# Delta layer: the order of the matmuls of one chunk, by array shape

## The diff under test

In `values` all eight products of the inverse and v are issued first and then, after the wait for w, all eight products of w and S. In `outputs` all eight products of S and q come first, ahead of the wait for `b_V`; then, for four heads at a time, the in-tile products and the new part of the state, as before. Each group still adds up in the same place of PSUM; only the first matmul into a bank carries the start flag. `b_u` is increased behind `b_gt` and again behind `b_Uv`, so that `old_weights` waits for the first alone and `values` for the second; DVE waits for its own `b_Uv` before it overwrites what that reads.

```
 def old_weights(i):
-    pe.wait_ge(b_u, i + 1)
+    pe.wait_ge(b_u, 2 * i + 1)
...
 def values(i, n):
     r = rows_of(i)[n]
+    pe.wait_ge(b_u, 2 * i + 2)
+    for h in range(HB_):
+        nc.tensor.matmul(both(0, P)[r, h, :], b_Uv[r, h, :], b_vt[r, i % 2, h, :], start=(h % 4 == 0), stop=False)
     pe.wait_ge(b_wc, i + 1)
     for hb in range(2):
         c = 4 * i + 2 * n + hb
         if c >= 2:
             pe.wait_ge(b_s, c - 1)
         for h in range(4 * hb, 4 * hb + 4):
-            out = both(0, P)[r, h, :]
-            nc.tensor.matmul(out, b_Uv[r, h, :], b_vt[r, i % 2, h, :], start=True, stop=False)
-            last = nc.tensor.matmul(out, b_wn[:, h, r], b_S[:, h, :], start=False, stop=True)
+            last = nc.tensor.matmul(both(0, P)[r, h, :], b_wn[:, h, r], b_S[:, h, :], start=False, stop=(h % 4 == 3))
         last.then_inc(b_vn, 1)
...
 def outputs(i, n):
     r = rows_of(i)[n]
-    pe.wait_ge(b_vnc, 4 * i + 2 * n + 2)
-    pe.wait_ge(b_kv, i + 1)
     if 2 * i + n >= 1:
         pe.wait_ge(b_oc, 2 * i + n)
+    for h in range(HB_):
+        nc.tensor.matmul(misc[3][:, h * CHUNK:(h + 1) * CHUNK], b_S[:, h, :], b_eg[:, i % 2, h, r], start=(h == 0), stop=False)
+    pe.wait_ge(b_kv, i + 1)
     for hb in range(2):
+        pe.wait_ge(b_vnc, 4 * i + 2 * n + hb + 1)
         for h in range(4 * hb, 4 * hb + 4):
-            out = misc[3][:, h * CHUNK:(h + 1) * CHUNK]
-            nc.tensor.matmul(out, b_S[:, h, :], b_eg[:, i % 2, h, r], start=True, stop=False)
-            nc.tensor.matmul(out, b_V[r, h, :], b_e2[r, i % 2, h, :], start=False, stop=True)
+            nc.tensor.matmul(misc[3][:, h * CHUNK:(h + 1) * CHUNK], b_V[r, h, :], b_e2[r, i % 2, h, :], start=False, stop=(h == HB_ - 1))
         for h in range(4 * hb, 4 * hb + 4):
             last = nc.tensor.matmul(both(1, P)[:, h, :], b_kd[r, i % 2, h, :], b_V[r, h, :], start=True, stop=True)
         last.then_inc(b_ob, 1)
...
 def first_level(i):
     dve.wait_ge(b_zp, lev(i, 0) + 1)
+    if i >= 1:
+        dve.wait_ge(b_u, 2 * i)
...
 def scaled(i):
-    nc.vector.tensor_tensor(b_gt[0:w, :, 0:wd], U, per(b_be, i, wd), ALU.mult)
+    nc.vector.tensor_tensor(b_gt[0:w, :, 0:wd], U, per(b_be, i, wd), ALU.mult).then_inc(b_u, 1)
     nc.vector.tensor_tensor(b_Uv[0:w, :, 0:wd], U, per(b_bv, i, wd), ALU.mult).then_inc(b_u, 1)
...
 dve.wait_ge(b_wc, QT + 1)
+dve.wait_ge(b_u, 2 * (QT + 1))
```

## The program it belongs to

```
u = einsum('bhncs,bhnse->bhnce', Tm, v * beta)
w = einsum('bhncs,bhnsd->bhncd', Tm, k * beta * exp(G))
attn = einsum('bhncd,bhnsd->bhncs', q, k) * dec
def step(S, xs):                       # one chunk after the other
    v_new = u_i - w_i @ S
    o_i = qe_i @ S + attn_i @ v_new
    S = S * dl_i + kd_i^T @ v_new      # state, 128 x 128 for each head
    return S, o_i
```

## Where the time went without the edit

| | |
|---|---|
| median of 3 runs | 3223.58 us (3214.03 to 3229.64) |
| profiled execution, its own time | 3220.44 us |
| its span in the trace | 3218.6 us |
| PE busy (share of the span) | 3019.4 us (94%) |
| DVE, ACT, POOL busy | 1403.1, 933.9, 616.6 us |
| mean granted clock of TensorE | 0.926 of full speed |

### Its profile

One profiled execution on the slowest core, in us unless ns is written; L12 is line 12 of the kernel. 1 busy time (PEld: TensorE's weight loads), 2 busy tenths in 40 slices (PEclk: granted clock), 3 DMA queues, 4 the chain that ended last, 5 costly groups with the idle time before them and its releaser, 6 DMA issues.

```text
span 3218.6 us, 55286 instructions
## 1 busy us (share of the span) xinstructions
PE 3019.4 (94%) x24181; PEld 2832.1 (88%) x24181; DVE 1403.1 (44%) x1904; ACT 933.9 (29%) x1634; POOL 616.6 (19%) x518
## 2 busy tenths in 40 slices
PE   7998799999999899999999993999999988899998
PEld 6996599999999777768999993999999983899998
DVE  4552443334675322243433347443356542443332
ACT  5554222222334211112322221222225542322222
POOL 0001141123210111002321142322140002322213
PEclk9998799999999866668999995999999988999999
DMA  3236333343323000212333330443332246234332
GB/s 106 74 89 187 109 99 125 124 131 115 95 75 82 2 1 1 54 53 60 119 120 124 122 113 24 130 128 125 120 124 64 83 133 193 61 120 127 123 125 98
DMA packets 440935, 318.48 MB, mean 99 GB/s; under 512 B 17181, under 2 KB 427470, under 8 KB 438359
## 3 DMA queue, kind: packets, MB, share of 16 engines
q1 hardware_dynamic: 430967, 277.19, 28.4%
q0 software_dynamic: 9728, 37.75, 3.7%
HBM read 299.62 MB, written 71.68 MB: 115 GB/s over the span
## 4 chain that ended last, share of the span: by engine, by line
PE 86%; DVE 6%; ACT 3%; issue 2%; DMA 2%; SPq 1%; POOL 0%; ACTq 0%; DVEq 0%; POOLq 0%
PE acc L210 66%; PE acc L939 2%; PE misc L926 1%; PE misc L1677 1%; PE misc L1678 1%; PE misc L883 1%; PE acc L1665 1%; PE misc L1628 1%; PE acc L1664 1%; PE misc L1639 1%; PE misc L1526 1%; PE acc L1680 1%; DMA s_kv<-cache_a_kv 1%; ACT a_sw L1063 1%; PE misc L829 1%
## 5 line engine op out<-in xcount | busy, mean ns | idle before, releaser
L210 PE MATMUL acc<-act_hi,w_hi 128*128 128x272 f32 x3856 | 814.7, 293 | 22.0 <-DVE act_lo L260 14.2
L210 PE MATMUL acc<-act_lo,w_hi 128*128 128x272 f32 x3856 | 800.4, 289 | 0.0
L210 PE MATMUL acc<-act_hi,w_lo 128*128 128x272 f32 x3856 | 800.1, 289 | 0.0
L195 DVE TENSOR_TENSOR w_lo<-w_raw,w_hi 128x1024 fp32r<-128x1024 f32 (+1 forms) x367 | 583.2, 1589 | 314.1 <-ACT w_hi L188 312.6
L210 PEld LDWEIGHTS acc<-act_hi,w_hi 128*128 128x128 f32 x3856 | 605.9, 189 | 29.3 <-issue 14.5
L210 PEld LDWEIGHTS acc<-act_lo,w_hi 128*128 128x128 f32 x3856 | 607.5, 189 | 0.0
L210 PEld LDWEIGHTS acc<-act_hi,w_lo 128*128 128x128 f32 x3856 | 607.0, 189 | 0.0
L188 ACT ACTIVATE w_hi<-w_raw 128x1024 fp32r<-128x1024 f32 (+1 forms) x367 | 388.0, 1057 | 737.5 <-PE acc L210 675.5
L210 PE MATMUL acc<-h_hi,w_hi 128*128 128x272 f32 x2048 | 425.5, 289 | 0.0
L210 PE MATMUL acc<-h_lo,w_hi 128*128 128x272 f32 x2048 | 422.4, 287 | 0.0
L210 PE MATMUL acc<-h_hi,w_lo 128*128 128x272 f32 x2048 | 421.9, 287 | 0.0
(11 more groups left out here) (361 smaller groups left out, 2738.2 us busy)
## 6 DMA issues: line engine op xcount, KB each, us to landing
w_raw<-mlp_w SPq DMA_DIRECT2D x256, 512.0 KB, 3.9
new_a_kv_s<-cache_a_kv SPq DMA_DIRECT2D x128, 381.0 KB, 4.5
s_kv<-cache_a_kv POOLq DMA_DIRECT2D x40, 768.0 KB, 6.1
w_raw<-a_w_in SPq DMA_DIRECT2D x54, 512.0 KB, 4.1
w_raw<-b_w_in SPq DMA_DIRECT2D x32, 512.0 KB, 4.1
w_raw<-a_w_out SPq DMA_DIRECT2D x16, 576.0 KB, 4.0
s_kv<-cache_a_kv POOLq DMA_DIRECT2D x32, 192.0 KB, 4.0
new_a_kv_s<-cache_a_kv SPq DMA_DIRECT2D x16, 372.0 KB, 4.6
```

The source lines that it names most:

```text
L195: nc.vector.tensor_tensor(w_lo[:, t.slot, 0:t.kt, :], w_raw[:, t.raw, 0:t.kt, :], w_hi[:, t.slot, 0:t.kt, :].bitcast(F32), ALU.subtract).t ...
L210: last = nc.tensor.matmul(acc[:, t.first % 2, s, 0:HALF], w[:, t.slot, k, :], a[:, k, s * HALF:(s + 1) * HALF], start=(k == 0 and i == 0), ...
```

## Expected

PE was taken to bound the stage, partly at 1.2 GHz. Fewer shape changes (34.5 us) and early L1652 (6.2) gave 41 us at today's clock; with more high clock 64, so 3223.6 - 64 = 3159 us, range 3130 to 3185.

## Measured

Change in run time: -2.6%.

The changed kernel takes 3139.28 us (median of 4 runs, 3138.47 to 3147.63) against 3224.12 before: a ratio of 0.9743, 95% interval 0.9724 to 0.9763, some 85 us less. The forecast was 3159, within 3130 to 3185. The profiled execution took 3138.51 us; its span fell by 81.9 us, from 3218.6 to 3136.7. Nearly all of that lies where the change is: from the first L1652 to the first matmul of the sample part it takes 209.7 us, and took 291.1.

A forecast was written before the change was run, and what follows sets the result against it.

The forecast's parts named there:

- the forecast's own 3143 to 3174: Whole kernel: the part of the range belonging to the main forecast of 3159 us, given a chance of 0.47.
- the case of the clock held high: Rival: clock high from the middle of `values(i,0)` to each block's end; 93 us saved, 3131; chance 0.25.
- the price of a change: `values` and `outputs`: each array-shape change costs PE 0.166 us at low clock, 0.124 at high; 34.5 us saved.
- the clock: Delta-layer stage: PE gets more high clock after grouping, raising the saving from 41 us to 64.
- The bound: Delta-layer stage: PE sets the end, busy 71 of 76.4 us per tile, and stays last after the change.
- The number of changes: `values` and `outputs`: 14 fewer shape changes in each of 8 + 8 calls, 224 in all.
- the 40 that the prediction worked out beside it: Same shape changes priced by the Trainium skill's 0.183 us cold and 0.166 warm: 40 us in place of 34.5.
- Weight loads in the new runs: Grouped runs: loads stay hidden though heads share rows; rival, not hidden: 33 us saved, 3190, chance 0.03.
- half an exposed load: Unhidden-load rival in `values`: half of 0.115 us added per instruction, so a matmul costs 0.54 us low, 0.27 high.
- The early L1652: Joints between tiles: L1652 waits for `b_gt` alone and starts earlier, 3 x 1.68 + 1.14 = 6.2 us saved.
- What brings the clock: Delta-layer stage: the clock rises after runs of one shape, so a rise was expected inside `values(i,0)`.
- Carried to the end in full?: After the stage: nothing changes there and the whole gain is carried to the end.

The follow-up runs named there:

- e4: Changed kernel with the pairs shifted by one head, so shapes alternate but no PSUM place is written twice in a row: 3201.5 us against 3229.5 before.
- e5: Kernel before, in its old order, with the inverse products of `values` on all 128 rows, giving one shape and another output: 3175.8 us against 3228.4.
- e2: Kernel before with only `outputs` grouped by shape and `b_u` counted twice; `values` still alternates: 3168.7 us against 3229.5.
- e8: Changed kernel; first `values`: w times S of chunk 0, then both chunks' inverse products side by side; second: w times S alone: 3119.5 us against 3227.2 before.
- e3: Kernel before with only `b_u` counted twice; `values` and `outputs` alternate as before: 3213.4 us against 3229.5.
- e7: Changed kernel with the inverse products of both chunks issued side by side in the first `values`: 3118.7 us against 3228.4 of the kernel before.
- e6: Changed kernel with the two runs of `values` swapped, w times S ahead of the inverse products: 3119.7 us against 3228.4 of the kernel before.

## Review

### Why the prediction was right, and what it mis-sized

The direction held, and so did the mechanism: each change of shape has its price, and the clock gives back more on top; what the prediction took to bring the clock did not hold. 85 us were saved where 64 were forecast; the time, 3139, is in the range, but just outside the forecast's own 3143 to 3174, on the side of the case of the clock held high, 3131. Both terms of the forecast that count, the price of a change and the clock, came out larger than summed.

- **The bound.** PE set the end before and does after; no idle time of PE appeared in front of L1666 or L1679, so neither the copy of v_new nor the state update became the last to arrive.
- **The number of changes and their price.** 14 fewer in each of 16 calls: e4 has the full price with the places apart, e5 none of it with the shape alone altered. The price itself was taken too low, 0.166 and 0.124 us where e5 gives 0.19 and 0.14. The slip is in the runs that were read as free of changes: the 3.60 and 1.89 us of L1720 reach to the start of a matmul of another shape, so each holds one change. 8 x 0.427 is 3.42 us, and the 0.18 up to 3.60 is that change. At the clock that each place had before, 161 x 0.189 + 63 x 0.142 make 39 us in place of 34.5, close to the 40 that the prediction worked out beside it and set aside. For the same reason calls in one shape came out a little below their sums: `values` at the low clock 7.15 us (7.2 to 7.5), at the high one 3.73 (4.0); `outputs` 5.70 at the high one (5.9) and 10.7 at the low one in e2 (11.3). The Trainium skill (TensorEngine Tiling (Array Packing), Key Properties) says that a change of tiling mode drains the engine and that another tile alone does not. The runs agree with both: 0.61 against 0.43 us in e4 and e5, and in e8 32 instructions that alternate between two tiles of one shape in 1.80 us.
- **Weight loads in the new runs.** All heads of a run use the same rows, and a load was hidden nevertheless: 3.55 us for 16 instructions of L1659 are 0.222 each, with the change at the run's end counted in; inside the run they start 0.213 apart, which is what 128 columns alone take, and with half an exposed load it would be 0.27. The Trainium skill's rule that a load overlaps only where the row group differs (TensorE: Matmul & The Clock Gate, The mechanism) does not hold for these; the same section also lets a load into the background weight buffer be pulled ahead, which the runs don't contradict.
- **The early L1652.** 6.2 us forecast for four joints; the idle time ahead of L1652 fell by 6.1 us in these four and by 0.3 in the fifth. The timeline of DVE and PE there, with `b_Uv` beside the matmuls and no longer ahead of them (the row of PE ends with the window):
```profile
1106.14 0.69 DVE L2139 TENSOR_TENSOR b_gt<-b_U,b_be 128x512 f32<-128x512 f32 x1
...
1106.75 1.76 DVE L2140 TENSOR_TENSOR b_Uv<-b_U,b_bv 128x512 f32<-128x512 f32 x1
...
1106.89 1.33 PE L1652 MATMUL misc<-b_gt,b_kt 64*128 64x64 f32 x10 [1.51 <-DVE b_gt L2139]
```
- **The clock, the larger of the two terms mis-sized.** The prediction had it lost in the last quarter of every `outputs` and won back in `below`: 7.2 us a call, 35.3 a block. Measured: `outputs(i,0)` never lost it in the first three tiles (5.70 each) and `outputs(i,1)` in two of three, late (6.8, 5.7, 6.7); blocks of 31.7, 28.8 and 31.7. In the other direction `values(i,0)` got no rise of its own in these tiles; it came in the L1628 behind it. That `values(i,0)` cost what was summed even so, 7.15 against 7.2, is luck: the sum had a rise inside the call and too high a price for a matmul. The last `outputs` stayed at the low clock as forecast (10.8 against 11.3). Taking 39 us for the changes and 6.2 for the joints off the 81.9 of span leaves some 36 us to the clock, where 23 were allowed for.
- **What brings the clock.** The prediction took the rise to follow runs of one shape. That is not what the runs show: L1652, L1628 and L1659, each of one shape, are 9 us without a rise in the changed kernel, and e2, e3 and e4 each have a tile in which it rises among alternating matmuls. Shown is that with fewer changes this stage has more of the high clock, 0.88 in place of 0.68 in the tile above; which activity brings it stays open.
- **Carried to the end in full?** Not quite: the sample part behind the stage is 3.7 us longer, with more of its runs at the low clock than before. The chain of waits of the changed kernel has these two among them (start, length, what):
```profile
1335.72 3.35 PE acc L1721 x16
...
1345.71 3.57 PE misc L1743 x4
```
  At the high clock they take 1.89 and 1.80. Why the clock falls there was not tested.

What stays open is why the clock rises and falls where it does, and with it why e8 gains nothing over e7: which tile has which clock differs from kernel to kernel, and no run here fixes the clock.

### What to carry to other kernels

Read small matmuls by their starts, at each of the two clock levels, and compare a mixed sequence with a run of one shape: where alternation shows a surplus, group by shape. Measure the run of one shape between starts inside it: a length up to the next row has a change in it. Here the clock gave back nearly as much again (36 us beside 39), so price such a change at both levels and put the difference into the range. Once grouped, try beginning the stage with the run that uses all rows of the array, or putting two half-height runs side by side: either was worth another 24 us here.

### What the runs showed of the hardware that was not expected

- In the first three tiles the clock rose in or right behind the first run of `values` that uses all 128 rows, and not in the 3.6 us of L1659 on 64 rows, though PE was as busy in both: swapping the two (e6) moved the rise forward by a run. It is no rule: in the changed kernel's last tile two runs on 128 rows stay at the low clock from end to end (timeline of PE after):
```profile
1296.37 3.67 PE L1666 MATMUL acc<-b_S,w_raw 128*64 128x128 f32 x16
...
1304.16 3.67 PE L1674 MATMUL misc<-b_eg,b_S 128*128 128x64 f32 x16
```
- A change of array shape costs PE 0.19 us at the low clock and 0.14 at the high one (e5 against before), 44 and 65% of what a float32 matmul of 128 moving columns takes. Adding to the place that the matmul just ahead wrote costs nothing that can be seen: 0.427 us a matmul with it in e5, and 0.213 an instruction, the same, inside the run of L1659 without it.
- L1652 had most of its time at the high clock, 2.15 us in the first tile of e3 and 2.14 in the second of the changed kernel, behind a standstill of 1.5 us, where it took 3.40 to 3.68 behind 3.2 us before. That the shorter standstill did it is not shown: the other tiles of the changed kernel have the same 1.5 us and 3.68.
